# Attention scores three groups ahead of the values instead of two, in an eight-core encoder layer

**Profile.** How to read it: one execution, slowest core, us unless ns; L and a number is a source line. 1 busy time by engine, 2 the same in 40 slices (tenths; PEclk the granted TensorE clock), 3 DMA queues, 4 the chain that set the end, 5 groups by cost and what they waited for, 6 DMA issues and landing times.

```text
span 2332.9 us, 38620 instructions; the slowest of 8 cores (2311.3 to 2332.9 us)
## 1 busy us (share of the span) xinstructions
PE 2035.5 (87%) x12178; PEld 1009.5 (43%) x12178; DVE 1241.4 (53%) x2092; ACT 1028.4 (44%) x1375; POOL 836.4 (36%) x957
## 2 busy tenths in 40 slices
PE   1898967999996767776868999999999999999996
PEld 1554533444442344454633444444444444444442
DVE  5464355878885977788844334242433324243312
ACT  2775753234323568886644333342333334333311
POOL 0077692111135758888732212121211212121101
PEclk9999988999998989998978999999999999999998
DMA  9899984676687795875669616356371735534240
GB/s 289 274 297 283 304 292 137 157 224 199 181 244 233 215 225 143 194 166 150 182 154 203 169 46 210 98 180 146 100 202 53 203 94 186 139 116 139 65 142 37
DMA packets 245027, 412.20 MB, mean 177 GB/s; under 512 B 109184, under 2 KB 144768, under 8 KB 230688
## 3 DMA queue, kind: packets, MB, share of 16 engines
q1 hardware_dynamic: 219216, 307.08, 46.5%
q0 software_dynamic: 19424, 81.42, 12.2%
q10 hardware_dynamic: 6192, 21.22, 2.7%
HBM read 351.42 MB, written 88.08 MB: 188 GB/s over the span
## 4 chain that ended last, share of the span: by engine, by line
PE 59%; DVE 11%; issue 9%; POOL 9%; DMA 6%; ACT 4%; DVEq 0%; SPq 0%; ACTq 0%; POOLq 0%
PE ps_h L1987 26%; PE ps_h L2010 13%; PE ps_fr L1967 5%; PE pj_ps L752 5%; DMA wam<-waT 3%; POOL t L596 3%; ACT pT L1201 2%; POOL XY L596 2%; DMA W_s<-Wt 2%; DVE junkc L1446 2%; DVE pT L1237 1%; DVE t L943 1%; PE ps_acc L1180 1%; PE ps_fr L1955 1%; DVE t L950 1%
## 5 line engine op out<-in xcount | busy, mean ns | idle before, releaser
L1987 PE MATMUL ps_h<-h2T,w 128*128 128x512 bf16 x2256 | 502.4, 380 | 5.1 <-ACT h2T L2082 4.7
L1909 POOL TENSOR_TENSOR sacc<-sacc,sqr 128x512 f32<-128x512 f32 x160 | 202.6, 1266 | 798.5 <-ACT sqr L2026 790.1
L1987 PEld LDWEIGHTS ps_h<-h2T,w 128*128 128x128 bf16 x2256 | 220.9, 98 | 280.6 <-issue 19.8
L2195 DVE TENSOR_TENSOR actT<-ps_h,silu 128x512 bf16<-128x512 f32 x176 | 121.8, 692 | 410.1 <-PE ps_h L1987 295.1
L2010 PE MATMUL ps_h<-actT,w_b 128*128 128x512 bf16 x1408 | 305.2, 379 | 0.0
L2100 ACT ACTIVATE silu<-ps_h 128x512 f32<-128x512 f32 x176 | 104.8, 595 | 381.3 <-PE ps_h L1987 379.3
L752 PE MATMUL pj_ps<-xn,win_b 128*128 128x512 bf16 x1088 | 255.0, 386 | 0.7 <-DVE vo L963 0.2
L1201 ACT ACTIVATE pT<-ps_s 128x1024 bf16<-128x1024 f32 x192 | 188.5, 1025 | 49.3 <-PE ps_s L1151 48.3
L2010 PEld LDWEIGHTS ps_h<-actT,w_b 128*128 128x128 bf16 x1408 | 137.8, 98 | 166.1
L1180 PE MATMUL ps_acc<-pT,vd 128*128 128x128 bf16 (+1 forms) x1280 | 121.4, 236 | 56.0 <-DVE pT L1237 54.4
L752 PEld LDWEIGHTS pj_ps<-xn,win_b 128*128 128x128 bf16 x1088 | 107.0, 99 | 138.2 <-issue 22.2
(11 more groups left out here) (238 smaller groups left out, 3204.8 us busy)
## 6 DMA issues: line engine op xcount, KB each, us to landing
xt<-xothT SPq DMA_DIRECT2D x48, 1024.0 KB, 13.0
w<-w1b SPq DMA_DIRECT2D x141, 256.0 KB, 3.2
w<-w3b SPq DMA_DIRECT2D x141, 256.0 KB, 3.9
xt<-xaT SPq DMA_DIRECT2D x24, 1024.0 KB, 13.6
Uc<-Us SPq DMA_DIRECT2D x64, 256.0 KB, 4.3
y_out<-xq POOLq DMA_DIRECT2D x32, 512.0 KB, 5.3
wam<-waT ACTq DMA_DIRECT2D x30, 512.0 KB, 11.1
xq<-xres POOLq DMA_DIRECT2D x7, 2048.0 KB, 9.1
```

Source lines behind the costliest of these rows:

```text
L1909: e.tensor_tensor(out=sacc[i % 2][:], in0=sacc[i % 2][:], in1=sqr[g % 2][:], op=ALU.add).then_inc(s_add, 1)
L1987: i = e.matmul(out=h_bank(tt, 2 * j + wi)[:], lhsT=w13[k % NW][:, wi, kc, :], rhs=h2T[:, kc, :], start=(kc == 0), stop=(kc == 7))
L2195: e.tensor_tensor(out=actT[:, j, :], in0=h_bank(tt, 2 * j + 1)[:], in1=silu[k % 2][:], op=ALU.mult).then_inc(s_act, 1)
```

**Starting point.**

| what | value |
|---|---|
| median of 3 runs | 2326.12 us (lowest 2326.02) |
| the profiled execution, its own time | 2334.41 us |
| its span (slowest core, core 2) | 2332.9 us |
| spans of the eight cores | 2311.3 to 2332.9 us |
| 838 to 1085 us, core 2: busy TensorE | 186.83 us |
| the same stretch: busy VectorE | 200.19 us |
| the same stretch: busy ScalarE | 202.04 us |
| the same stretch: busy GpSimd | 211.86 us |
| the same stretch: granted TensorE clock | 0.96 |

**Computes.**

```python
DILATION_BRANCHES = ((128, 1), (512, 4), (2048, 16))      # window, dilation
...
for kp, vp, half, dil in branches:
    offs = jnp.arange(-half, half + 1, dil)
    pos = qpos[:, None] + offs[None, :]
    ...
    sc = jnp.einsum('bqhd,bqnhd->bhqn', qb, kg, preferred_element_type=jnp.float32) * scale
    ...
    p = jnp.exp(sc - m)
    den = jnp.sum(p, axis=-1, keepdims=True)
    o = jnp.einsum('bhqn,bqnhd->bqhd', p / den, vg.astype(jnp.float32))
```

**Modification.** LOOK goes from 2 to 3: TensorE computes the scores of group n and then the values of group n - 3. A fourth buffer `pT` is added and the exponential of group n waits for the values of group n - 4 instead of n - 3. The two buffers of scores stay two. The evictions of `acc_ps`, which stand in VectorE's and ScalarE's loops behind the work on group n, now belong to group n - 3. The memory of the fourth buffer comes from one of the two staging buffers of `w_o`; a filler keeps all later addresses.

```diff
-        LOOK = 2
+        LOOK = 3
...
-            wos = [sb(f"wos{i}", [128, 1024], F32, pb) for i in range(2)]
+            wos = sb("wos", [128, 1024], F32, pb)
+            pT.append(sb("pT3", [128, 2, 512], BF16, pb))
+            fillP = sb("fillP", [128, 2048 // 4], F32, pb)
...
-  lhsT=varr[d][p % 2][:, chunk, r, 2 * h:2 * h + 128], rhs=pT[m % 3][:, h, cols_],
+  lhsT=varr[d][p % 2][:, chunk, r, 2 * h:2 * h + 128], rhs=pT[m % 4][:, h, cols_],
...
         def act_b_wo_ld(e, n):
-            if n >= 2:
-                e.wait_ge(s_wo, n - 1)
-            e.dma_start(out=wos[n % 2][:], in_=w_o.ap()[n * 128:(n + 1) * 128, :]).then_inc(s_wos[n % 2], 16)
+            if n:
+                e.wait_ge(s_wo, n)
+            e.dma_start(out=wos[:], in_=w_o.ap()[n * 128:(n + 1) * 128, :]).then_inc(s_wos, 16)
...
                     e.wait_ge(s_sc, n + 1)
-                    if n >= 3:
-                        e.wait_ge(s_pvB, n - 2)
-                    e.activation(out=pT[n % 3][:], in_=s_ps[n % 2][:], func=AF.Exp, scale=0.125).then_inc(s_ex, 1)
+                    if n >= 4:
+                        e.wait_ge(s_pvB, n - 3)
+                    e.activation(out=pT[n % 4][:], in_=s_ps[n % 2][:], func=AF.Exp, scale=0.125).then_inc(s_ex, 1)
```

More of the change, by code:

```diff
@@ L1007, in build @@
         s_wo = sem("s_wo")
-        s_wos = [sem(f"s_wos{i}") for i in range(2)]
+        s_wos = sem("s_wos")
         s_evD = sem("s_evD")
@@ L1179, in pe_b @@
                         for chunk, cols_, o_ap, bank in pv_pieces(kind, d, r, b0, h):
-                            i = e.matmul(out=o_ap, lhsT=varr[d][p % 2][:, chunk, r, 2 * h:2 * h + 128], rhs=pT[m % 3][:, h, cols_],
+                            i = e.matmul(out=o_ap, lhsT=varr[d][p % 2][:, chunk, r, 2 * h:2 * h + 128], rhs=pT[m % 4][:, h, cols_],
                                          start=(h, bank) not in started, stop=False, skip_group_check=True)
@@ L1185, in act_b_wo_ld @@
         def act_b_wo_ld(e, n):
-            if n >= 2:
-                e.wait_ge(s_wo, n - 1)
-            e.dma_start(out=wos[n % 2][:], in_=w_o.ap()[n * 128:(n + 1) * 128, :]).then_inc(s_wos[n % 2], 16)
+            if n:
+                e.wait_ge(s_wo, n)
+            e.dma_start(out=wos[:], in_=w_o.ap()[n * 128:(n + 1) * 128, :]).then_inc(s_wos, 16)
         def act_b_wo(e, n):
-            e.wait_ge(s_wos[n % 2], 16 * (n // 2 + 1))
-            e.activation(out=wo[:, n, :], in_=wos[n % 2][:], func=AF.Copy, scale=cols[:, C_AG + n:C_AG + n + 1]).then_inc(s_wo, 1)
+            e.wait_ge(s_wos, 16 * (n + 1))
+            e.activation(out=wo[:, n, :], in_=wos[:], func=AF.Copy, scale=cols[:, C_AG + n:C_AG + n + 1]).then_inc(s_wo, 1)
         def act_b(e):
@@ L1236, in dve_b @@
                     di = DILS.index(seq[n][1][4])
-                    e.tensor_tensor(out=pT[n % 3][:], in0=pT[n % 3][:], in1=maskT[:, di, :].unsqueeze(1).to_broadcast([128, 2, 512]),
+                    e.tensor_tensor(out=pT[n % 4][:], in0=pT[n % 4][:], in1=maskT[:, di, :].unsqueeze(1).to_broadcast([128, 2, 512]),
                                     op=ALU.mult).then_inc(s_pm, 1)
```

**Effect.** About level: a run takes 0.42% more time than it did.

The changed kernel takes 2339.6 us against 2329.36 us of the kernel before in the same comparison: a ratio of 1.0042, with a 95% interval of 1.0031 to 1.0053. It is slower by 0.42%, about 10 us, where the forecast was 4 us faster.

What follows compares the result with a forecast made beforehand. The prediction took attention to gain about 10 us, but GpSimd's chain to end the stage once attention ends 4.2 us earlier, so about 4 us come through: 2326.1 - 4 = 2322 us, range 2315 to 2329.

Steps and rivals of the forecast that it cites:

- The change takes nothing from GpSimd's chain: Attention stage: GpSimd's serial chain was taken as unchanged, ending at 1082.53 us and becoming last once attention ends 4.2 us earlier.
- TensorE's order starves the exponentials: Attention stage: next scores stand behind values awaiting late masks; LOOK = 3 could close at most 39 us of ScalarE's idle time.
- Attention gains about 10 us: Of 39 us, about 19 lie in d16 phases; of the remaining 20, part is store waits, leaving about 10 us.
- nothing of it in the phases of dilation 16: In d16 phases two groups take VectorE 1.27 us of evictions and about 1.3 of masks, against 1.94 us of exponentials.
- The barrier doesn't see all of it: Stage end: VectorE ends at 1086.74 us, GpSimd's chain at 1082.53, so the stage shortens by only about 4 us.
- GpSimd's steps could last longer beside a denser VectorE: Strongest way to end slower: chain grows 5% of 212 busy us, 10.6 us, ending at 1093 us, for 2332 us.
- The single staging buffer of `w_o` costs nothing: Its next load is issued several groups after the copy that frees it, so no cost was expected.

**Why the prediction was wrong.**

The main cause of the outcome: the look-ahead shortens attention by 19 us, but the stage it lies in ends with another engine. GpSimd's serial chain for the state-space branch was last already on six of eight cores, and its end moved from 244.7 to 255.0 us after the stage's start, because VectorE's mask products (the multiplications of the probabilities by the mask) hold its steps and now come closer together and more often in pairs. The stage grew from 246.6 to 256.5 us, and the kernel by 0.42%.

Point by point:

- **The change takes nothing from GpSimd's chain, so the chain keeps its length: this is the step that failed.** Its instructions and its order are the same, but a step that takes 0.32 us free is held by the mask products it meets and takes up to 1.98 us where it meets a pair of them. The sum took the chain as fixed. It grew by 10.3 us. With the mask product replaced by an operation of the same length that reads one SBUF input, the chain lasts 151 us with either look-ahead, so 104 us of the 255 in the changed kernel, and 94 of the 245 before, come from the mask products.
- **TensorE's order starves the exponentials, and a third group of look-ahead frees them: right.** TensorE's waits for masked probabilities went from 54.4 to 0.4 us, and putting the look-ahead alone back to two gave the time before again (ratio 0.9987, interval 0.9968 to 1.0007), with the new buffers in place.
- **Attention gains about 10 us, nothing of it in the phases of dilation 16, where VectorE was taken to be full: too small, and wrong for those phases.** It gained 19.3 us in the changed kernel and 17.7 us when both kernels ran with a shortened GpSimd chain. From the first to the last exponential of each phase, the four phases of dilation 16 went from 79.5 to 69.8 us in all, and the four of dilations 1 and 4 from 155.4 to 143.1 us (means of eight cores). Full use of VectorE had been read from one short stretch. With the mask product replaced in both kernels attention gained 10.1 us, but there too the phases of dilation 16 gave 9.4 us of it.
- **The barrier doesn't see all of it, since GpSimd's chain ends only 4.2 us before VectorE: right in kind, wrong in size.** The 4.2 us were read from core 2, the slowest core of the profiled run and the only one where VectorE was clearly last. On core 3 GpSimd ended at 1069.5 us and VectorE at 1064.3 us. There was no 4 us to win on most cores.
- **GpSimd's steps could last longer beside a denser VectorE, named as the way to end slower: the right mechanism, at a price that was too low.** The growth of 5% (10.6 us) was an assumption; that it came so near the measured 10.3 us is luck. It was priced at 2332 us, since it again counted from core 2. Counted from the cores where GpSimd was last, 10 us of chain are 10 us of time, as measured. The trace of the kernel before spoke for it; operations of one line and one shape stood there within 12 us of each other (start us, us):

```profile
868.77 1.98 POOL L1513 TENSOR_TENSOR hP<-hP,hQ 128x64 f32<-128x64 f32 x1
...
879.84 0.32 POOL L1513 TENSOR_TENSOR hP<-hP,hQ 128x64 f32<-128x64 f32 x1
```

- **The single staging buffer of `w_o` costs nothing: right**, by the same run with the look-ahead put back.

Three runs close the sum. With 20 of the 63 paired steps (four small operations each) left out of the chain, the changed kernel took 2309.8 us and the kernel before 2322.0 us, 20 and 5 us under the whole kernel before measured beside each, so the look-ahead's gain was there and was hidden. With all work kept, but the two evictions of a bank set apart so that mask products seldom follow back to back, a paired step of the chain fell from 3.35 to 2.99 us, the stage from 256.5 to 242.6 us, and the kernel became faster than the one before (ratio 0.9976, interval 0.9965 to 0.9988). Whether the pairs or the density of products weighs more in the 10 us stays open: that last run thins both. Density alone doesn't set the chain's length, since beside the kernel before that run has the same products in an attention 7 us shorter, and its chain is 3.8 us shorter.

**What to carry to other kernels.**

Before making one engine's work denser, ask which engine is last at the next barrier on every core, not on the slowest one, and whether it shares something with the engine that becomes denser. Look for that sharing in the spread of one instruction form: where steps of one shape took 0.32 us or 1.98 us, as here, the long ones were held by a neighbour, and their length changed with its schedule. Where such a neighbour can't be avoided, spread its blocking instructions out between ones that don't block.

**What the runs showed of the hardware.**

- A GpSimd step is often not let in between two mask products of VectorE that stand back to back. Of the steps of the chain still under way when the first of two such products ended, 346 of 452 in the changed kernel ended only behind the second (122 of 241 in the kernel before); the others ended about 0.18 us behind the first, and the second product took 0.80 us in place of 0.68. Holds by a single product add 0.41 us on average in the changed kernel, holds by a run of two 1.32 us.
- The hold can begin before the product does, by their recorded starts. In the changed kernel a GpSimd step starts at 866.12 us, 0.51 us ahead of a pair of products, while VectorE still evicts from PSUM, and would have been over by 866.44; it ends at 868.10 us. Some three in ten of that kernel's holds by products begin ahead of them.
- The eviction that adds a PSUM operand to an SBUF operand doesn't hold GpSimd: in the rows below, from the changed kernel, a GpSimd step at 870.44 us takes its 0.32 us beside such an eviction. Nor does a copy from PSUM: with the mask product replaced by a one-input maximum, steps of 0.32 us run beside the copy at 867.68 us, and none of the chain's 63 first products is over 334 ns.
- The hold can go the other way. The step at 870.90 us starts 0.06 us ahead of a pair of mask products and takes its free 0.32 us, the one at 871.37 us is let in between the two, and the pair takes 1.61 us in place of 1.28.

```profile
869.76 1.27 DVE L1229 TENSOR_TENSOR acc<-ps_acc,acc 65x512 f32<-65x512 f32 x2
...
870.44 0.32 POOL L1515 TENSOR_TENSOR hP<-hP,hQ 128x64 f32<-128x64 f32 x1
870.90 0.32 POOL L1517 TENSOR_TENSOR Gx<-hP,Gx 128x64 f32<-128x64 f32 x1
870.96 1.61 DVE L1239 TENSOR_TENSOR pT<-pT,maskT 128x1024 bf16<-128x1024 bf16 x2
...
871.37 0.58 POOL L1512 TENSOR_TENSOR hP<-Gx,A 128x64 f32<-128x64 f32 x1
```

- The length of the denser attention goes with TensorE's clock: with the mask product replaced, the two cores with a granted clock of 0.97 in the stage ended attention at 220.6 and 222.1 us, the six with 0.93 to 0.95 at 225.9 to 233.1 us, in the same execution (full speed is 2.4 GHz). TensorE was busy 189.2 us on the fastest of them and 194.5 us on the slowest, 5 us more; what made the rest of the 12.5 us between them stays open.
